# A new order of the events of a hybrid decoder layer on eight cores

### Which function is being tuned?

```python
hn = rms_norm(h, norm_pre)                       # x is 1024 x 1024
q, k, v, z_attn, f_logit, u_pool, z_pool = split(hn @ w_in)   # 1024 columns each, f_logit 16
log_f = log_sigmoid(f_logit + b_f)
attn = forgetting_attention(q, k, v, log_f)      # 16 heads x 64, logits + c[t] - c[s], causal
attn = attn * silu(z_attn)
pool = multi_scale_pool(u_pool, w_pool, pool_scale) * silu(z_pool)   # trailing means 2/4/8/16
mix = concatenate([attn, pool]) @ w_out          # 2048 -> 1024
h = h + rms_norm(mix, norm_post)
h = h + sigmoid(h @ w_pg) * (p @ w_pe)
```

### What was edited?

Only the string ORDER differs: the same events stand in another sequence. With it change what follows from the string, which is the numbering of the weight slots (by their first use), the place of each in the ring, the PSUM bank of each unit and the counts of the waits. The parts of the string for the start and for the last stages:

```diff
--- before.py
+++ after.py
 ORDER = """
-xsplit0.0 l0 v0.0:0 xload0.0 s0 l1 s1 xsplit0.1 xsplit0.2 xsplit0.3 l4 s4 xload0.1 xload0.2 xload0.3 l5 s5 l2
-xload0.4 xload0.5 l3 xload0.6 s2 v0.1:0 v0.2:0 v0.3:0 xsplit0.4 xsplit0.5 s3 xsplit0.6 xsplit0.7 square0 square1
-square2 xload0.7 smalls v0.0:1 v0.1:1 v0.2:1 tload0 tload1 tload2 v0.3:1 v0.0:2 tload3 v0.0:3 v0.1:2 v0.1:3 v0.2:2
...
-scores11 collect9 k6.0:0 k6.0:1 values10 zp0.0:7 k6.0:2 v3.2! v3.3:0 v3.3:1 v3.3:2 cload11 shift11 zp0.0! v3.3:3
-v3.3:4 collect10 l93 l92 v3.3:5 v3.3:6 v3.3:7 s90 exp11 turn11 turned11 zs2 k6.0:3 k6.0! l91 cload12 s92 k6.1:0
-k6.1:1 s91 k6.1:2 l94 k6.1:3 pt0.0:0 v3.3! l96 kst6.0 s93 zp1.0:0 zp1.0:1 zp1.0:2 zp1.0:3 values11 k6.1! s94 s96
-scores12 kst6.1 l95 s95 l97 s97 shift12 l101 s101 l98 s98 l107 exp12 zp1.0:4 pt0.0! zp1.0:5 l100 collect11 s100 l99
-s99 zt2.0:0 zp1.0:6 zp1.0:7 l104 turn12 turned12 zp1.0! l102 s102 cload13 scores13 shift13 exp13 k7.0:0 k7.0:1
-k7.0:2 k7.0:3 k7.0! k7.1:0 gated0.4 kst7.0 zt2.0! l105 s105 cload14 k7.1:1 gated4.6 k7.1:2 l103 k7.1:3 l108 turn13
-l106 l118 l111 values12 pt1.0:0 k7.1! pt1.0! kst7.1 l117 s104 collect12 s103 s106 turned13 l109 op0.0:0 l112
-scores14 shift14 late0 op0.0:1 op0.0:2 l114 s107 s111 l116 s108 l110 l121 s109 s117 op0.0:3 exp14 op0.0:4 l113
-op0.0:5 op0.0:6 s112 s110 values13 l115 collect13 turn14 cload15 s115 turned14 op0.0:7 op1.0:0 l119 s114 s113 l124
-oa0.0 scores15 shift15 s118 op1.0:1 s116 s119 l125 l120 zs3 oa0.1 l128 op1.0:2 op1.0:3 s121 exp15 s120 p_split l122
-op1.0:4 s124 values14 l126 s128 s122 l123 s123 s126 collect14 l132 s132 op1.0:5 op1.0:6 l130 zt3.0:0 zt3.0! l133
-s133 turn15 turned15 s125 op1.0:7 l127 s127 op0.0! s130 late1 l129 l135 oa1.0 l131 oa1.1 oa2.0 oa2.1 oa3.0 oa3.1
-s129 values15 collect15 gated6.7 l137 gated7.8 l134 s131 oa4.0 l138 oa4.1 oa5.0 s137 s134 l136 oa5.1 s135 l146 mix
-oa6.0 oa6.1 oa7.0 s136 oa7.1 pe0.0:0 pe0.0:1 late2 pe1.0:0 pe1.0:1 ht0.0:0 s138 ht0.0! l142 s142 ht1.0:0 ht1.0! l140
...
+xload0.0 xsplit0.0 l0 s0 xsplit0.1 xload0.1 xload0.2 xload0.3 xsplit0.2 xsplit0.3 l1 s1 l2 s2 l5 s5 xload0.4
+xload0.5 xsplit0.4 xsplit0.5 l3 s3 xload0.6 xload0.7 l4 s4 tload0 tload1 tload2 tload3 xsplit0.6 xsplit0.7 smalls
+consts xload1.0 l7 square0 v0.0:0 v0.1:0 v0.2:0 v0.3:0 square1 square2 v0.0:1 v0.1:1 v0.2:1 v0.3:1 k0.0:0 k0.0:1
...
+v3.3:6 v3.3:7 v3.3! l93 l90 s90 l94 k6.0:1 l96 exp11 k6.0:2 s93 values10 cload12 k6.0:3 k6.0! zp1.0:0 k6.1:0 k6.1:1
+l92 s92 l95 k6.1:2 k6.1:3 turn11 zp1.0:1 s94 kst6.0 l97 zp1.0:2 zp1.0:3 l98 zs2 zp1.0:4 pt0.0:0 scores12 collect10
+s95 k6.1! turned11 values11 kst6.1 zp1.0:5 s96 zp1.0:6 zp1.0:7 s98 shift12 s97 exp12 turn12 k7.0:0 pt0.0! k7.0:1
+k7.0:2 l100 l99 s100 l104 s99 s104 scores13 turned12 collect11 l101 zp1.0! s101 shift13 l114 l103 s103 k7.0:3
+pt1.0:0 pt1.0! k7.1:0 cload13 k7.0! l107 s114 exp13 k7.1:1 cload14 gated0.4 k7.1:2 k7.1:3 k7.1! kst7.0 kst7.1
+values12 collect12 op0.0:0 s107 l106 s106 l102 s102 zt2.0:0 l127 s127 l126 s126 l105 s105 l109 s109 zt2.0! turn13
+turned13 scores14 shift14 l108 s108 l116 l110 s110 exp14 gated4.6 s116 l124 l111 op0.0:1 op0.0:2 s111 op0.0:3
+op0.0:4 op0.0:5 op0.0:6 op0.0:7 op0.0! l118 s118 l115 values13 l113 s113 l112 s112 l117 s115 s117 s124 collect13
+cload15 scores15 shift15 op1.0:0 op1.0:1 op1.0:2 turn14 turned14 l132 s132 oa0.0 l120 s120 op1.0:3 op1.0:4 op1.0:5
+exp15 zs3 l121 late0 s121 l119 oa0.1 s119 l122 s122 l125 l123 oa1.0 oa1.1 oa2.0 values14 collect14 l133 l129 turn15
+turned15 l135 s125 l130 s123 op1.0:6 op1.0:7 oa2.1 zt3.0:0 l128 s129 l138 l140 p_split l134 s135 l131 s130 late1
+late2 zt3.0! s128 oa3.0 values15 collect15 gated6.7 gated7.8 s131 s133 l137 s134 mix oa3.1 s137 oa4.0 oa4.1 oa5.0
+l136 s136 l141 oa5.1 oa6.0 oa6.1 l144 oa7.0 oa7.1 pe0.0:0 pe0.0:1 pe1.0:0 ht0.0:0 ht0.0! s138 l139 s139 s140 l142
...
```

More of the change, by code:

```diff
@@ L65 @@
 ORDER = """
-xsplit0.0 l0 v0.0:0 xload0.0 s0 l1 s1 xsplit0.1 xsplit0.2 xsplit0.3 l4 s4 xload0.1 xload0.2 xload0.3 l5 s5 l2
-xload0.4 xload0.5 l3 xload0.6 s2 v0.1:0 v0.2:0 v0.3:0 xsplit0.4 xsplit0.5 s3 xsplit0.6 xsplit0.7 square0 square1
-square2 xload0.7 smalls v0.0:1 v0.1:1 v0.2:1 tload0 tload1 tload2 v0.3:1 v0.0:2 tload3 v0.0:3 v0.1:2 v0.1:3 v0.2:2
-xload1.0 v0.2:3 square3 xload1.1 xload1.2 xload1.3 v0.3:2 l8 v0.3:3 consts v0.0:4 v0.0:5 v0.1:4 tload4 k0.0:0 k0.0:1
-k0.0:2 k0.0:3 tload5 tload6 tload7 v0.1:5 v0.2:4 v0.2:5 v0.3:4 v0.3:5 rinv0 l12 v0.0:6 v0.0:7 v0.1:6 xsplit1.0
@@ L71 @@
[L71 to L100, removed]
@@ L101 @@
-v3.0! kst5.0 kst5.1 zp0.0:0 l82 v3.1:2 v3.1:3 v3.1:4 v3.1:5 zp0.0:1 v3.1:6 s82 zp0.0:2 zp0.0:3 l86 shift9 exp9
-v3.1:7 v3.2:0 v3.2:1 v3.1! l84 s84 v3.2:2 zt1.0:0 l89 v3.2:3 s86 zt1.0! s89 turn9 l85 s85 turned9 scores10 shift10
-zp0.0:4 zp0.0:5 zp0.0:6 values9 exp10 cload10 l87 s87 l88 l90 v3.2:4 v3.2:5 v3.2:6 v3.2:7 s88 turn10 turned10
-scores11 collect9 k6.0:0 k6.0:1 values10 zp0.0:7 k6.0:2 v3.2! v3.3:0 v3.3:1 v3.3:2 cload11 shift11 zp0.0! v3.3:3
-v3.3:4 collect10 l93 l92 v3.3:5 v3.3:6 v3.3:7 s90 exp11 turn11 turned11 zs2 k6.0:3 k6.0! l91 cload12 s92 k6.1:0
@@ L116 @@
-s129 values15 collect15 gated6.7 l137 gated7.8 l134 s131 oa4.0 l138 oa4.1 oa5.0 s137 s134 l136 oa5.1 s135 l146 mix
-oa6.0 oa6.1 oa7.0 s136 oa7.1 pe0.0:0 pe0.0:1 late2 pe1.0:0 pe1.0:1 ht0.0:0 s138 ht0.0! l142 s142 ht1.0:0 ht1.0! l140
-l145 s140 l139 s139 l141 s141 l143 s143 s146 l144 g0.0:0 g0.0:1 g0.0:2 g0.0:3 g0.0:4 g0.0:5 g0.0:6 g0.0:7 g1.0:0
-g1.0:1 g1.0:2 s144 s145 l148 s148 op1.0! l147 s147 l149 s149 l150 s150 l151 s151 pe0.0! g0.0! pe1.0! g1.0:3 g1.0:4
-g1.0:5 g1.0:6 g1.0:7 g2.0:0 g2.0:1 g2.0:2 g1.0! g2.0:3 g2.0:4 g2.0:5 g2.0:6 g2.0:7 g2.0!
+xload0.0 xsplit0.0 l0 s0 xsplit0.1 xload0.1 xload0.2 xload0.3 xsplit0.2 xsplit0.3 l1 s1 l2 s2 l5 s5 xload0.4
@@ new lines @@
+xload0.5 xsplit0.4 xsplit0.5 l3 s3 xload0.6 xload0.7 l4 s4 tload0 tload1 tload2 tload3 xsplit0.6 xsplit0.7 smalls
+consts xload1.0 l7 square0 v0.0:0 v0.1:0 v0.2:0 v0.3:0 square1 square2 v0.0:1 v0.1:1 v0.2:1 v0.3:1 k0.0:0 k0.0:1
+v0.0:2 v0.0:3 v0.1:2 xload1.1 xload1.2 v0.1:3 v0.2:2 v0.2:3 v0.3:2 v0.3:3 xload1.3 v0.0:4 v0.0:5 v0.1:4 v0.1:5
+v0.2:4 v0.2:5 v0.3:4 v0.3:5 v0.0:6 v0.0:7 v0.1:6 square3 rinv0 v0.0! xsplit1.0 xsplit1.1 k0.0:2 k0.0:3 tload4 s7
+v0.1:7 v0.1! xsplit1.2 v0.2:6 v0.2:7 v0.2! xsplit1.3 v0.3:6 v0.3:7 l6 xsplit1.4 spread0 k0.1:0 v0.4:0 v0.4:1 v0.5:0
@@ new lines @@
+xsplit1.5 v0.3! xsplit1.6 xsplit1.7 v0.5:1 v0.6:0 v0.6:1 v0.7:0 v0.7:1 v0.4:2 v0.4:3 v0.5:2 tload5 tload6 v0.5:3
+v0.6:2 v0.6:3 v0.7:2 l12 l8 k0.0! s6 v0.7:3 v0.4:4 l10 v0.4:5 v0.5:4 v0.5:5 square4 v0.6:4 s8 v0.6:5 v0.7:4 v0.7:5
+square5 l9 s9 square6 square7 rinv1 q0.0:0 k0.1:1 v0.4:6 l11 v0.4:7 v0.5:6 v1.0:0 v0.4! s10 v0.5:7 s11 k0.1:2 k0.1:3
+v0.6:6 tload7 s12 v0.6:7 v0.7:6 q0.0:1 q0.0:2 v0.5! l15 s15 v0.7:7 l14 s14 spread1 v1.0:1 v1.0:2 l13 s13 v0.6! v0.7!
+masks halo f_act v1.0:3 v1.0:4 v1.0:5 v1.0:6 v1.0:7 q0.0:3 v1.1:0 v1.1:1 v1.1:2 l16 s16 q0.0:4 q0.0:5 v1.1:3 q0.0:6
@@ new lines @@
+v1.1:4 v1.1:5 l17 s17 v1.0! q0.0:7 l21 f_log s21 l18 v1.1:6 v1.1:7 v1.2:0 v1.2:1 s18 l20 s20 f_turn v1.2:2 v1.2:3
+k0.1! q0.0! f_sum v1.2:4 v1.2:5 v1.2:6 qt0.0:0 cstore v1.2:7 v1.3:0 v1.3:1 v1.3:2 v1.3:3 v1.3:4 v1.3:5 v1.1! v1.2!
+k1.0:0 kst0.0 kst0.1 l19 s19 k1.0:1 k1.0:2 l23 qt0.0! s23 scores0 shift0 l24 s24 v1.3:6 u0.0:0 v1.3:7 v1.3! cload0
+u0.0:1 k1.0:3 k1.0! exp0 u0.0:2 u0.0:3 kst1.0 l25 l22 turn0 s22 k1.1:0 k1.1:1 s25 u0.1:0 k1.1:2 scores1 turned0 l27
+s27 u0.1:1 u0.0! u0.1:2 u0.1:3 u0.1! l26 k1.1:3 unorm0 u1.0:0 u1.0:1 cload1 slide0.0 s26 pool0 u1.0:2 u1.0:3 u1.1:0
@@ new lines @@
+u1.1:1 shift1 k1.1! l28 s28 l32 u1.1:2 s32 u1.1:3 l33 l34 l29 s33 plsplit0 s29 kst1.1 l30 u1.0! u1.1! s30 values0
+collect0 l31 s31 k2.0:0 k2.0:1 k2.0:2 s34 k2.0:3 k2.0! q1.0:0 unorm1 l37 s37 slide1.0 u2.0:0 u2.0:1 slide1.1 exp1
+turn1 turned1 u2.0:2 u2.0:3 pool1 scores2 shift2 u2.1:0 u2.1:1 u2.1:2 u2.1:3 cload2 l35 s35 l36 s36 plsplit1 kst2.0
+l42 s42 u2.0! l38 u2.1! exp2 unorm2 q1.0:1 slide2.0 slide2.1 slide2.2 s38 l41 s41 l39 s39 q1.0:2 q1.0:3 values1
+collect1 scores3 k2.1:0 k2.1:1 l40 s40 l43 q1.0:4 q1.0:5 turn2 q1.0:6 q1.0:7 s43 pool2 u3.0:0 cload3 u3.0:1 l44
@@ new lines @@
+turned2 plsplit2 q1.0! shift3 u3.0:2 u3.0:3 l51 s51 s44 qt1.0:0 l45 l46 u3.0! s45 values2 qt1.0! k2.1:2 l47 s46
+u3.1:0 l48 u3.1:1 u3.1:2 u3.1:3 s47 exp3 collect2 u3.1! s48 l50 s50 l49 s49 unorm3 k2.1:3 k2.1! lin0.0:0 lin0.0:1
+lin0.0! turn3 turned3 kst2.1 slide3.0 l56 cload4 slide3.1 v2.0:0 v2.0:1 v2.0:2 v2.0:3 slide3.2 slide3.3 pool3 l54
+s54 values3 l52 s52 l53 s53 lin1.0:0 plsplit3 scores4 shift4 l57 s57 k3.0:0 k3.0:1 s56 k3.0:2 lin1.0:1 lin1.0!
+k3.0:3 v2.0:4 exp4 k3.1:0 turn4 k3.0! l55 s55 k3.1:1 cload5 turned4 l60 scores5 shift5 collect3 exp5 s60 k3.1:2
@@ new lines @@
+k3.1:3 kst3.0 z0.0:0 k3.1! l58 v2.0:5 z0.0:1 values4 s58 v2.0:6 v2.0:7 v2.0! v2.1:0 v2.1:1 l62 turn5 l59 s59 z0.0:2
+z0.0:3 z0.0:4 kst3.1 v2.1:2 v2.1:3 v2.1:4 turned5 v2.1:5 s62 v2.1:6 v2.1:7 collect4 v2.2:0 l61 s61 l64 v2.2:1 s64
```

(17 more changed lines are left out.)

### What did one profiled run look like?

One profiled execution on the slowest core, in us unless ns is written; L12 is line 12 of the kernel. 1 busy time (PEld: TensorE's weight loads), 2 busy tenths in 40 slices (PEclk: granted clock), 3 DMA queues, 4 the chain that ended last, 5 costly groups with the idle time before them and its releaser, 6 DMA issues.

```text
span 353.0 us, 5411 instructions; the slowest of 8 cores (348.0 to 353.0 us)
## 1 busy us (share of the span) xinstructions
PE 335.9 (95%) x2040; PEld 294.9 (84%) x2040; DVE 245.7 (70%) x449; ACT 212.3 (60%) x395; POOL 0.2 (0%) x4
## 2 busy tenths in 40 slices
PE   8899999999999899999999999999999997996895
PEld 8798999998988789889988988998888875874675
DVE  2718457747699899648436872765659879687894
ACT  3869775647376586428351844555455559566883
POOL 0000000000000000000000000000000000000000
PEclk9999999999999999999999999999999996999988
DMA  7999733537595865224632835165256659999841
GB/s 181 314 333 321 248 76 95 156 82 151 128 173 159 244 202 148 89 61 119 147 93 67 246 105 151 45 155 152 50 170 175 182 144 287 199 306 260 303 126 59
DMA packets 29001, 59.13 MB, mean 168 GB/s; under 512 B 3328, under 2 KB 3968, under 8 KB 28976
## 3 DMA queue, kind: packets, MB, share of 16 engines
q1 hardware_dynamic: 28976, 58.79, 60.3%
HBM read 58.19 MB, written 0.59 MB: 167 GB/s over the span
## 4 chain that ended last, share of the span: by engine, by line
PE 81%; DMA 10%; DVE 3%; ACT 2%; SPq 2%; issue 2%; DVEq 0%
PE pj L631 19%; PE pj L644 17%; PE pj L641 16%; DMA w_raw<-w 5%; PE pv L850 4%; PE tp L653 3%; PE pj L751 3%; PE pj L638 3%; DMA cb<-c_scratch 3%; PE pj L635 2%; DMA x_raw<-xq 2%; PE sc L825 2%; PE sc L826 2%; DVE w_l L1098 2%; PE sc L631 2%
## 5 line engine op out<-in xcount | busy, mean ns | idle before, releaser
L1098 DVE TENSOR_TENSOR w_l<-w_raw,w_h 128x512 fp32r<-128x512 f32 (+1 forms) x152 | 99.1, 686 | 32.8 <-ACT w_h L857 32.1
L857 ACT ACTIVATE w_h<-w_raw 128x512 fp32r<-128x512 f32 (+1 forms) x152 | 89.9, 627 | 36.7 <-DMA w_raw<-w 35.9
L631 PE MATMUL pj<-w_h,x_hl 128*128 128x256 f32 (+2 forms) x248 | 77.6, 313 | 1.0 <-ACT x_hl L930 1.0
L644 PE MATMUL pj<-w_l,x_hl 128*128 128x256 f32 (+2 forms) x228 | 70.0, 307 | 0.0
L641 PE MATMUL pj<-w_h,x_hl 128*128 128x256 f32 (+2 forms) x228 | 70.0, 307 | 0.0
L631 PEld LDWEIGHTS pj<-w_h,x_hl 128*128 128x128 f32 x248 | 47.3, 191 | 3.2 <-ACT x_hl L930 1.2
L631 PE MATMUL pj<-x_hl,w_h 128*128 128x512 f32 x120 | 47.7, 398 | 0.0
L644 PEld LDWEIGHTS pj<-w_l,x_hl 128*128 128x128 f32 x228 | 43.4, 190 | 2.4 <-DVE w_l L1098 0.4
L641 PEld LDWEIGHTS pj<-w_h,x_hl 128*128 128x128 f32 x228 | 43.5, 191 | 1.8 <-issue 0.2
L644 PE MATMUL pj<-x_hl,w_h 128*128 128x512 f32 x92 | 35.9, 390 | 0.0
L641 PE MATMUL pj<-x_hl,w_l 128*128 128x512 f32 x92 | 35.9, 390 | 0.0
(11 more groups left out here) (206 smaller groups left out, 605.4 us busy)
## 6 DMA issues: line engine op xcount, KB each, us to landing
w_raw<-w SPq DMA_DIRECT2D x148, 256.0 KB, 4.1
cb<-c_scratch SPq DMA_DIRECT2D x16, 512.0 KB, 6.0
tok<-x_tok SPq DMA_DIRECT2D x8, 512.0 KB, 12.1
x_raw<-xq SPq DMA_DIRECT2D x8, 256.0 KB, 7.9
x_raw<-xq SPq DMA_DIRECT2D x4, 512.0 KB, 14.6
w_raw<-w SPq DMA_DIRECT2D x3, 272.0 KB, 7.7
gpost_b<-g_post SPq DMA_DIRECT2D x1, 512.0 KB, 10.9
x_own<-x_tok SPq DMA_DIRECT2D x1, 512.0 KB, 10.2
```

The costliest lines, as they stand in the source:

```text
L631: pe.matmul(dst, a_h, b_h, start=start, stop=False)
L644: return pe.matmul(dst, a_h, b_l, start=False, stop=stop)
L857: return act.activation(dst, src, ACT.Copy, scale=scale)
L1098: dve.tensor_tensor(slot_at(w_l, m), slot_at(w_raw, m), f32(slot_at(w_h, m)), ALU.subtract).then_inc(w_lo, 1)
```

### What were the times without the change?

| what | value |
| --- | --- |
| time, median of 3 runs | 354.54 us (354.51 to 368.33) |
| profiled execution | 354.54 us, span 353.0 us on the slowest core |
| spans of the eight cores | 348.0 to 353.0 us |
| TensorE (PE) matmul busy | 335.9 us, 95%, 2040 matmuls |
| VectorE (DVE) busy | 245.7 us, 70% |
| ScalarE (ACT) busy | 212.3 us, 60% |
| PE busy from 0 to 10 and from 10 to 20 us | 7.91 and 9.43 us |
| PE busy from 40 to 100 us, and from 140 to 280 us | 60.00 and 140.00 us |
| DMA | 59.13 MB, mean 168 GB/s |

### Faster or slower?

Run time went down by 1.3%.

The new order took 349.91 us (median of 13 runs, 348.06 to 382.29) beside 354.46 us for the kernel before (352.83 to 369.64). The runs above 360 us of either kernel had one die at a lower clock and are left out of the ratio, which is 0.9868 with a 95% interval of 0.9847 to 0.9889: 4.7 us faster, inside the forecast range and inside 2%.

A forecast was written before the change was run, and what follows sets the result against it. TensorE was taken to bound nearly the whole kernel, busy 335.9 of 353.0 us. Of 5.6 us saved at the last keys, half was kept, 2.8 us, with nothing for the head: 351.5 us predicted, range 347.0 to 358.0.

The forecast's parts named there:

- the only large gap the change touches: Ahead of scores14: TensorE's 3.02 us wait for the last keys, to shrink to 0.8 us with no drop of the clock.
- The term of 5.6 us for that place: Wait for the last keys before scores14: 2.2 us of idle plus 3.4 us of clock off the path.
- 2.2 us of gap: Ahead of scores14: idle of 0.8 us instead of 3.0.
- 3.4 us of clock: From 280 to 300 us: half speed for 6.8 us, costing 3.4 us, expected to vanish.
- Nothing for the head: Start of the kernel: no gain, since x arrives at the rate of the DMA engines in both orders.
- Half comes back behind the last use of x: Loads filling the DMA engines from 320 to 330 us: TensorE arriving earlier waits longer, leaving 2.8 of 5.6 us.
- The way in which it could have been slower: Last head's sums broadcast later, behind more weight loads: another 4 us idle with a clock fall, about 362 us; slower chance 0.08.

The follow-up runs named there:

- new start alone: Kernel before with only the events ahead of v1.0:0 (some 60 us of work) in the new sequence, against the kernel before on chip B: ratio 0.9989, median 353.80 us.

### Why was the prediction right, and where its sum was not?

**What caused the result.** TensorE bounds this kernel, and the new order lets it idle less: 12.0 us instead of 16.3 in the mean of the eight cores of the two profiled executions, with the same matmuls, and without the half-clock stretches that had followed the longest gap. The larger part comes from the new sequence of the last two key units (head pair 7) and of all that follows them. Put alone behind the old beginning it made the kernel 0.75% faster (0.9925, 0.9909 to 0.9942) and took 2.0 us off the mean span of the cores, of the 3.4 to 3.5 us that the whole change takes off. The main cause in it is the wait for the last keys with the fall of the clock behind it: with the new order kept and only these keys put back behind the turned pooling output, the gap ahead of the scores of head 14 (scores14), which reads them, grew from 1.2 to 3.3 us, and the mean span rose by 1.5 us. The new sequence ahead of the last two key units, alone, made the kernel 0.31% faster (0.9969, 0.9949 to 0.9988; 0.5 us of mean span), and is worth 1.5 us where the new end is there already (3.5 less 2.0). Together the whole change is 1.32% (0.9868, 0.9847 to 0.9889).

**The direction and the place were right.** The prediction said that the only large gap the change touches is the wait of scores14 for the last keys, held up by the gating and by the pooling output drained ahead of them, and that the clock would not fall once it is short. The gap went from 3.02 to 1.21 us. The forecast was 0.8, from two errors that nearly cancel: VectorE ended the split 4.2 us after the start of the last key matmul and not 3.5, since it began only 0.72 us after it, and TensorE had 3.1 us of other work instead of 2.7. The clock from 290 to 300 us went from a mean of 0.85 over the cores, six of eight below 1.00, to 1.00 on all.

**The term of 5.6 us for that place was too large.** It was 2.2 us of gap and 3.4 us of clock. The gap measured 1.8. The 3.4 us are those of the slowest core, which ran 6.8 us at half clock from 280 to 300 us, where the others ran 3.4 us or none; the eight cores lose 1.5 us in the mean from 290 to 300 (10 us times 0.15). Even on the slowest core a part of the 6.8 us cost nothing: the clock fell at about 292.3 us, and TensorE idled until 293.42. Windows of half a microsecond of the kernel before, on that core (us, busy of PE, PEld, DVE, ACT, granted clock, DMA share, GB/s; POOL is 0.00):

```profile
292.00:292.50 0.50, 0.00 (x0) 0.00 (x0) 0.50 (x1) 0.47 (x2) 0.00 (x0) 0.84 1.12 393
292.50:293.00 0.50, 0.00 (x0) 0.00 (x0) 0.49 (x2) 0.50 (x1) 0.00 (x0) 0.50 1.01 352
```

By runs: with twelve matmuls filling the gap in the old order, so that the wait stayed and the clock held, the kernel was 2.4 us faster (0.9933), where the sum has 3.4 for the clock; with the keys put back in the new order, filling the gap gave back 0.75 us of mean span, and clock and wait together were worth 1.5 us. The step that was too large is the clock's: one core's trace was taken for all. The time is that of the slowest core, and which core loses clock is not fixed.

**"Nothing for the head" was wrong.** The forecast took the work ahead of the last keys as unchanged, since x arrives at the rate of the DMA engines. TensorE's idle time in the first 280 us fell from 4.9 to 3.3 us in the mean of the cores: from 2.7 to 1.8 in the first 20 us and from 2.0 to 1.2 from 80 to 140 us, with 0.3 more between them. So there was idle time to be won at the start too, and what it is worth by itself stays open: with the new start alone TensorE idled 1.7 us in the first 20 us, yet the kernel took 0.9989 of the time before (0.9967 to 1.0011), an interval that leaves room for 1 us. The gain of the middle, the sequence of u, q, lin and v pieces with their splits, was left out of the sum too.

**"Half comes back behind the last use of x" fits the last keys moved alone, and was wrong for the whole change.** TensorE was to arrive earlier at the loads and wait there. With only the last keys put back in the new order, idle time from 280 to 300 us rose from 1.6 to 3.4 us and the mean clock from 290 to 300 us fell from 1.00 to 0.83, another 1.7 us, yet the mean span rose by only 1.5 us. So about half of what was lost at that place did not reach the span, and 0.7 us of it shows as less idle time from 300 to 340 us (2.7 us instead of 3.4; one profiled execution each). The whole change more than made up for it: idle time from 300 to 340 us fell from 4.6 to 3.3 us in the mean of the cores, and the DMA engines were no fuller (shares of 0.82 to 0.90 against 0.87 to 0.96). The forecast had put nothing for what the new sequence of loads and splits gains there. In the new order twelve weights of the output projection are split ahead of scores14 instead of seven, five of them instead of four ahead of the last key matmuls; that this keeps TensorE supplied is argued from the order, and no run took it apart.

The misses lie on both sides: a term too large, a loss that did not show in the whole, and a gain at the head put at nothing. Their sum, 2.8 us (354.5 less 2.8 is 351.7; the forecast said 351.5), lay within 2 us of the measured 4.7, and that it came so near is in part luck. The way in which it could have been slower, a late broadcast of the last head's sums, did not come: 9.18 us against 8.89.

**Moving the keys alone is not enough.** With only the last pair drained first in the old order the kernel gained 0.44% (0.9956, 0.9936 to 0.9976). The gap ahead of scores14 was gone, but ScalarE came 1.40 us late with the next weight, and four cores still lost clock. The new order has turned the pooling output before the keys are finished, so that little waits behind them: besides the gap of 1.2 us, TensorE idles 0.4 us from 280 to 300 us in the mean of the cores.

On the clock, the Trainium skill, "TensorE: Matmul & The Clock Gate", section "HAM oscillation — how this bites in real kernels", says that waits between groups of matmuls can bring TensorE back to its lower rate, so that the next group starts slow. The traces agree: behind the 3.3 us gap 128 x 512 matmuls follow at 0.42 us, elsewhere at 0.23, and with the gap filled the clock holds. Its section "What's actually happening" says that the gate's measuring does not start with the kernel, so the point of change moves from run to run. The traces are in keeping with this: behind the same 3.0 us gap six of eight cores fell and two did not.

What stays open: what the start and the middle events each bring of the 1.6 us of idle time saved ahead of 280 us, and the share of the last pair in the kernel's own time, for which the intervals (0.9905, 0.9867 to 0.9943, against 0.9932, 0.9908 to 0.9955) are too wide.

### What carries over to other kernels?

Where one in-order engine drains several results, put first the drain on which the bounding engine waits next, but look at what then stands behind it: moving the keys alone moved the wait to a weight's split, while finishing the other drain earlier removed it. Price a gap of a TensorE-bound kernel with the clock behind it, and take that price from all cores, not from the slowest one's trace. A gap that can't be removed can be filled with matmuls nobody reads; here that gave 0.67%.

### What did the runs show of the hardware?

How often a gap ahead of scores14 cost clock from 290 to 300 us, by cores of one execution each: 1.2 us (new order) none of eight, 1.5 to 2.4 us (old start, new end) one, a core with 2.0, while the one with 2.4 kept its clock; 3.0 us (before) six and (new start alone, chip B) five; 3.3 us (keys back, two executions) eight and six; 4.1 us (new start, old end) eight. With the gap filled none, in either order. With the keys drained first in the old order there was no such gap, and four cores fell all the same, behind two waits of 1.40 and 0.40 us for a weight. Where these falls were read in steps of half a microsecond, the clock stood at 0.50, half speed.

The clock also fell where TensorE showed no idle time, and to another level. With the keys back, on chip B, core 4 from 20 to 80 us, and two short windows of it:

```profile
20.00:80.00 60.00, 59.97 (x391) 55.11 (x390) 35.12 (x67) 38.94 (x72) 0.00 (x0) 0.92 0.60 177
24.00:26.00 2.00, 2.00 (x16) 1.96 (x14) 0.95 (x4) 1.66 (x4) 0.00 (x0) 0.81 1.06 355
34.00:36.00 2.00, 2.00 (x19) 2.00 (x18) 2.00 (x4) 1.40 (x3) 0.00 (x0) 1.00 0.90 293
```

It is busy 59.97 of 60 us at a mean clock of 0.92: the clock stood at 0.81 for about 28 us ahead of 60 us, on all four cores of this die, and for 5 to 7 us on the other four; in the traces from chips A and C no core stood at 0.81 there. Core 4 issued 391 matmuls where the new order on another chip has 403 at 1.00 in the rows shown for it. The kernel before had a mean clock of 0.9861 on that chip against 0.9915 and 0.9927 on the others, and took 354.4 us against 352.7 and 353.0. No run shows what brought these falls.
